# Dilated attention with the first block of each sequence as one step of four head pairs, and five token buffers

**Profile.** One profiled execution on the slowest core, in us unless ns is written; L12 is line 12 of the kernel. 1 busy time (PEld: TensorE's weight loads), 2 busy tenths in 40 slices (PEclk: granted clock), 3 DMA queues, 4 the chain that ended last, 5 costly groups with the idle time before them and its releaser, 6 DMA issues. The chain is left out here.

```text
span 4443.7 us, 65945 instructions
## 1 busy us (share of the span) xinstructions
PE 4009.2 (90%) x24975; PEld 3244.0 (73%) x24975; DVE 2086.1 (47%) x4641; ACT 1436.2 (32%) x3276; POOL 601.0 (14%) x669
## 2 busy tenths in 40 slices
PE   7999999799669799999979859889999979979799
PEld 4777789577558688778857657767777757758687
DVE  5364111167566542111127567632760456657554
ACT  5001344156322310144227522421111466721211
POOL 3021000033020210000012210031430000000100
PEclk8999999999889899999999979999999989989899
DMA  5244221631246422222252325432111133357221
GB/s 190 88 155 135 78 77 62 231 114 56 102 175 221 175 97 73 93 75 77 110 191 100 114 81 209 175 143 84 68 70 67 46 119 104 98 192 265 81 81 62
DMA packets 235565, 525.88 MB, mean 118 GB/s; under 512 B 55118, under 2 KB 105762, under 8 KB 225906
## 3 DMA queue, kind: packets, MB, share of 16 engines
q1 hardware_dynamic: 211634, 440.59, 28.3%
q0 software_dynamic: 23616, 81.06, 5.0%
HBM read 330.43 MB, written 191.13 MB: 117 GB/s over the span
## 5 line engine op out<-in xcount | busy, mean ns | idle before, releaser
L72 PE MATMUL tm_tacc<-tm_tw_hi,hT_hi 128*128 128x384 f32 (+1 forms) x1120 | 414.0, 370 | 18.4 <-DVE tm_tw_lo L906 9.6
L73 PE MATMUL tm_tacc<-tm_tw_lo,hT_hi 128*128 128x384 f32 (+1 forms) x1120 | 409.8, 366 | 0.0
L74 PE MATMUL tm_tacc<-tm_tw_hi,hT_lo 128*128 128x384 f32 (+1 forms) x1120 | 409.7, 366 | 0.0
L72 PE MATMUL tz_tacc<-tz_tw_hi,hT_hi 128*128 128x512 f32 x896 | 359.4, 401 | 5.6 <-POOL tz_tw_lo L935 3.5
L72 PE MATMUL cm_acc<-hT_hi,cm_wb_hi 128*128 128x512 f32 (+1 forms) x912 | 362.1, 397 | 0.0
L74 PE MATMUL tz_tacc<-tz_tw_hi,hT_lo 128*128 128x512 f32 x896 | 355.1, 396 | 0.0
L73 PE MATMUL tz_tacc<-tz_tw_lo,hT_hi 128*128 128x512 f32 x896 | 354.9, 396 | 0.0
L73 PE MATMUL cm_acc<-hT_lo,cm_wb_hi 128*128 128x512 f32 (+1 forms) x912 | 344.3, 378 | 0.0
L74 PE MATMUL cm_acc<-hT_hi,cm_wb_lo 128*128 128x512 f32 (+1 forms) x912 | 344.3, 377 | 0.0
L788 DVE SCALAR_TENSOR_TENSOR tm_ds<-tm_dg,tm_ds 128x512 f32<-128x512 f32 (+1 forms) x40 | 25.6, 639 | 533.6 <-ACT tm_ds L782 533.6
L72 PEld LDWEIGHTS tm_tacc<-tm_tw_hi,hT_hi 128*128 128x128 f32 x1120 | 210.9, 188 | 60.4 <-DVE tm_tw_lo L906 13.9
(11 more groups left out here) (383 smaller groups left out, 8721.5 us busy)
## 6 DMA issues: line engine op xcount, KB each, us to landing
scr_z<-tz_tz SPq DMA_DIRECT2D x112, 256.0 KB
scr_zcm<-cm_zo SPq DMA_DIRECT2D x96, 256.0 KB, 2.0
scr_ztm<-tm_tz SPq DMA_DIRECT2D x68, 256.0 KB, 2.0
scr_xres<-out_x POOLq DMA_DIRECT2D x34, 512.0 KB, 4.2
cm_area<-in_w_ada POOLq DMA_DIRECT2D x64, 256.0 KB, 3.1
scr_z<-out_xn POOLq DMA_DIRECT2D x32, 512.0 KB, 4.9
mo_z<-scr_z SPq DMA_DIRECT2D x16, 1024.0 KB, 5.1
tz_traw<-in_w_in SPq DMA_DIRECT2D x7, 2048.0 KB, 8.7
```

The source lines that it names most:

```text
L72: nc.tensor.matmul(out, ah, bh, start=start, stop=False)
L73: nc.tensor.matmul(out, ah, bl, start=False, stop=False)
L74: return nc.tensor.matmul(out, al, bh, start=False, stop=stop)
```

**Starting point.**

| | before |
|---|---|
| time, median of 3 runs (range) | 4442.22 us (4438.66 to 4449.01) |
| span of the profiled execution | 4443.7 us |
| PE busy, whole span | 4009.2 us (90%) |
| DVE / ACT busy, whole span | 2086.1 us / 1436.2 us |
| dilated attention: first token transpose to last output copy | 3573.3 to 3925.4 us |
| 3600 to 3640 us (first branch): PE / DVE / ACT busy of 40 us | 33.23 / 24.28 / 26.07 us |
| 3840 to 3880 us (third branch): PE / DVE / ACT busy of 40 us | 37.85 / 24.03 / 30.70 us |

**Task.**

```python
DILATIONS = ((128, 1), (512, 4), (2048, 16))
BLK = 128
...
    qs = split(q).reshape(B * r, nb, BLK, H, D)
    kb = split(k).reshape(B * r, nb, BLK, H, D)
    vb = split(v).reshape(B * r, nb, BLK, H, D)
    k_prev = jnp.pad(kb, ((0, 0), (1, 0), (0, 0), (0, 0), (0, 0)))[:, :-1]
    v_prev = jnp.pad(vb, ((0, 0), (1, 0), (0, 0), (0, 0), (0, 0)))[:, :-1]
    kk = jnp.concatenate([k_prev, kb], axis=2)
    vv = jnp.concatenate([v_prev, vb], axis=2)
    scores = jnp.einsum('nbqhd,nbkhd->nbhqk', qs, kk).astype(jnp.float32) * (HEAD_DIM ** -0.5)
...
    scores = jnp.where(valid[None, :, None], scores, NEG)
    m = jnp.max(scores, axis=-1, keepdims=True)
    e = jnp.exp(scores - m)
    den = jnp.sum(e, axis=-1, keepdims=True)
    out = jnp.einsum('nbhqk,nbkhd->nbqhd', (e / den).astype(v.dtype), vv)
    lse = (m + jnp.log(den))[..., 0]
```

**Change tried.** A block at the head of a sequence becomes one step with all four head pairs; the others stay two steps. Four pairs of one 128-key half then fill the same scores bank, transpose banks and tiles that two pairs of two halves fill in an ordinary step. The 96 steps become 75. Token buffers go from three to five, and a token block is loaded five blocks ahead; value blocks three ahead instead of two; the tokens are spread four half blocks ahead instead of three. Output buffers go from three to four.

```diff
-    NS = 2 * NB
+    steps = [(n, pairs) for n, (br, r, c, b) in enumerate(blocks) for pairs in (((0, 1), (2, 3)) if b else ((0, 1, 2, 3),))]
+    NS = len(steps)
+    opens = [[n for n, _ in steps].index(m) for m in range(NB)]
+    ends = [s for s in range(NS) if s + 1 == NS or steps[s + 1][0] != steps[s][0]]
     NU = 2 * NX
-    AHEAD = 3
+    AHEAD = 4
...
-        x = [P.sb(f"x{j}", [128, D]) for j in range(3)]
+        x = [P.sb(f"x{j}", [128, D]) for j in range(5)]
...
-        ot = [P.sb(f"ot{j}", [128, 2, 128]) for j in range(2)]
-        o = [P.sb(f"o{j}", [128, ORW]) for j in range(3)]
+        ot = [P.sb(f"ot{j}", [128, 4, 128]) for j in range(2)]
+        o = [P.sb(f"o{j}", [128, ORW]) for j in range(4)]
...
+        def slots(s):
+
+            n, pairs = steps[s]
+            return [(p, w) for p in pairs for w in halves(n)]
+
+        def spans(s):
+
+            n, pairs = steps[s]
+            w = 128 * len(halves(n))
+            return [(p, w * j // 256, w * j % 256, w) for j, p in enumerate(pairs)]
...
-                    if t >= 3:
-                        sp.wait_ge(x_mm, 2 * t - 4)
-                    sp.dma_start(x[t % 3][:, :], io["z2"][t * 128:(t + 1) * 128, 0:D]).then_inc(ld[t % 3], 16)
+                    if t >= 5:
+                        sp.wait_ge(x_mm, 2 * t - 8)
+                    sp.dma_start(x[t % 5][:, :], io["z2"][t * 128:(t + 1) * 128, 0:D]).then_inc(ld[t % 5], 16)
 
                 def load_v(n):
                     if n >= 5:
-                        sp.wait_ge(pv_mm, 2 * (n - 3))
+                        sp.wait_ge(pv_mm, ends[n - 4] + 1)
                     sp.dma_start(vp[n % 5][:, :], value_rows(n)).then_inc(lv[n % 5], 16)
-                for n in range(3):
+                for n in range(2):
                     load_x(n)
-                for n in range(2):
+                load_v(0)
+                for n in range(2, 5):
+                    load_x(n)
+                for n in range(1, 3):
                     load_v(n)
                 for n in range(NB):
-                    if n + 3 < NX:
-                        load_x(n + 3)
-                    if n + 2 < NB:
-                        load_v(n + 2)
+                    if n + 5 < NX:
+                        load_x(n + 5)
+                    if n + 3 < NB:
+                        load_v(n + 3)
                     if n % 4 == 2 and n // 4 < KC:
                         fw.load(sp, io, raw, n // 4)
                     if n == NB - 8:
                         fw.load_spatial(sp, io)
                     sp.wait_ge(o_ev, n + 1)
-                    sp.dma_start(rows(n), o[n % 3][:, :]).then_inc(out[n % 3], 16)
-                for j in range(3):
-                    sp.wait_ge(out[j], 16 * (NB // 3))
+                    sp.dma_start(rows(n), o[n % 4][:, :]).then_inc(out[n % 4], 16)
+                for j in range(4):
...
                 def scores(s):
-                    n = s // 2
-                    if s % 2 == 0:
+                    n = steps[s][0]
+                    if s == opens[n]:
                         pe.wait_ge(x_ev, 2 * min(n, NX - 1) + 2)
                     if s >= 2:
                         pe.wait_ge(m_ok, s - 1)
-                    hs = halves(n)
-                    for a in range(2):
-                        p = 2 * (s % 2) + a
+                    for p, a, c, w in spans(s):
                         for h in range(2):
-                            last = nc.tensor.matmul(S[h][s % 2][:, 256 * a + 128 * hs[0]:256 * a + 256],
-                                                    queries(h, p, n), keys(h, p, n, hs[0] - 1), start=True, stop=True)
+                            last = nc.tensor.matmul(S[h][s % 2][:, 256 * a + c:256 * a + c + w],
+                                                    queries(h, p, n), keys(h, p, n, halves(n)[0] - 1), start=True, stop=True)
                     last.then_inc(s_mm, 1)
...
+                    for j, (p, w) in enumerate(slots(s)):
+                        at = 128 * pairs.index(p)
+                        for h in range(2):
+                            last = nc.tensor.matmul(OT[64 * h:64 * h + 64, at:at + 128],
+                                                    vp[(n - 1 + w) % 5][:, 128 * p + 64 * h:128 * p + 64 * h + 64], pt[s % 2][:, j // 2, 2 * h + j % 2, :],
+                                                    start=(w == hs[0]), stop=(w == 1), skip_group_check=True)
...
+                    n, pairs = steps[s]
                     pe.wait_ge(ot_ev, s + 1)
-                    if s % 2 == 0 and s >= 2:
-                        pe.wait_ge(o_ev, s // 2)
-                    for a in range(2):
-                        c = 128 * (2 * (s % 2) + a)
-                        last = nc.tensor.transpose(O[:, c:c + 128], ot[s % 2][:, a, :], keep["ident"][:, :])
+                    if s == opens[n] and n >= 1:
+                        pe.wait_ge(o_ev, n)
+                    for j, p in enumerate(pairs):
+                        last = nc.tensor.transpose(O[:, 128 * p:128 * p + 128], ot[s % 2][:, j, :], keep["ident"][:, :])
...
                 def maxima(s):
-                    n = s // 2
+                    n = steps[s][0]
                     dve.wait_ge(s_mm, s + 1)
-                    if s % 2 == 0 and n >= 3:
-                        dve.wait_ge(out[n % 3], 16 * (n // 3))
-                    c0 = 128 * halves(n)[0]
-                    for a in range(2):
-                        if s >= 2:
-                            dve.wait_ge(t_mm[a], s - 1)
+                    if s == opens[n] and n >= 4:
+                        dve.wait_ge(out[n % 4], 16 * (n // 4))
+                    if s >= 2:
+                        dve.wait_ge(t_mm[0], s - 1)
+                        dve.wait_ge(t_mm[1], s - 1)
+                    for p, a, c, w in spans(s):
                         for h in range(2):
-                            c = 512 + 4 * (s % 2) + 2 * a + h
-                            last = nc.vector.tensor_tensor_reduce(out=s_sb[s % 2][:, a, h, c0:256], in0=S[h][s % 2][:, 256 * a + c0:256 * a + 256],
-                                                                  in1=band[:, blocks[n][0], c0:256], scale=-1.0, scalar=HIGHEST, op0=ALU.add, op1=ALU.min,
-                                                                  accum_out=o[n % 3][:, c:c + 1])
+                            m = 512 + 2 * p + h
+                            last = nc.vector.tensor_tensor_reduce(out=s_sb[s % 2][:, a, h, c:c + w], in0=S[h][s % 2][:, 256 * a + c:256 * a + c + w],
+                                                                  in1=band[:, blocks[n][0], 256 - w:256], scale=-1.0, scalar=HIGHEST, op0=ALU.add, op1=ALU.min,
+                                                                  accum_out=o[n % 4][:, m:m + 1])
                     last.then_inc(m_ok, 1)
...
-                    src = T[a][:, :].rearrange("p (a b) -> p a b", b=128)
-                    if len(halves(s // 2)) == 2:
-                        nc.vector.tensor_copy(pt[s % 2][:, a, :, :], src).then_inc(t_ev[a], 1)
-                    else:
-                        nc.vector.tensor_copy(pt[s % 2][:, a, 1::2, :], src[:, 1::2, :]).then_inc(t_ev[a], 1)
+                    nc.vector.tensor_copy(pt[s % 2][:, a, :, :], T[a][:, :].rearrange("p (a b) -> p a b", b=128)).then_inc(t_ev[a], 1)
...
                 def exps(s):
-                    n = s // 2
+                    n = steps[s][0]
                     act.wait_ge(m_ok, s + 1)
-                    c0 = 128 * halves(n)[0]
-                    for a in range(2):
+                    at = spans(s)
+                    for i, (p, a, c, w) in enumerate(at):
                         for h in range(2):
-                            c = 512 + 4 * (s % 2) + 2 * a + h
-                            last = act.activation(s_sb[s % 2][:, a, h, c0:256], s_sb[s % 2][:, a, h, c0:256], ACT.Exp, scale=-1.0,
-                                                  bias=o[n % 3][:, c:c + 1], accum_out=o[n % 3][:, c + 8:c + 9])
-                        last.then_inc(e_ok, 1)
+                            m = 512 + 2 * p + h
+                            last = act.activation(s_sb[s % 2][:, a, h, c:c + w], s_sb[s % 2][:, a, h, c:c + w], ACT.Exp, scale=-1.0,
+                                                  bias=o[n % 4][:, m:m + 1], accum_out=o[n % 4][:, m + 8:m + 9])
+                        if i + 1 == len(at) or at[i + 1][1] != a:
+                            last.then_inc(e_ok, 1)
...
+                    k = len(steps[s][1])
                     act.wait_ge(pv_mm, s + 1)
                     if s >= 2:
                         act.wait_ge(back_mm, s - 1)
-                    act.activation(ot[s % 2][:, :, :], OT[:, 0:256].rearrange("p (a b) -> p a b", b=128), ACT.Copy).then_inc(ot_ev, 1)
+                    act.activation(ot[s % 2][:, 0:k, :], OT[:, 0:128 * k].rearrange("p (a b) -> p a b", b=128), ACT.Copy).then_inc(ot_ev, 1)
...
-                    if s >= 3 and s % 2:
```

(21 more changed lines are left out.)

**Predicted.** It took TensorE to bound the first branch of the dilated attention and a loop through an old output block's store the last; -16.3 + 34 - 4 + 2 = +16 gave 4458 us, within 4445 to 4470, with chance 0.75 of slower.

**Outcome.** New time over old: 1.0057, so slower.

| | before | after |
|---|---|---|
| time, median | 4441.8 us (4438.66 to 4449.01, 4 runs) | 4462.89 us (4460.76 to 4467.99, 4 runs) |
| span of the profiled execution | 4443.7 us | 4459.0 us |
| first token transpose to last output copy | 3573.31 to 3925.41: 352.10 us | 3564.98 to 3942.37: 377.39 us |
| first token transpose to output copy of block 0 | 22.37 us | 25.54 us |
| output copy 0 to 15 (first branch) | 133.41 us | 118.96 us |

The ratio of after to before is 1.0057 (1.0045 to 1.0069): slower. The medians differ by 21.1 us, and the dilated attention alone grows by 25.3 us. The two spans differ by less, 15.3 us, since in the profiled execution of after the attention began 8.3 us earlier and what follows it was 1.7 us shorter, in code that is the same in both kernels.

What follows compares the result with a forecast made beforehand.

Steps and rivals of the forecast that it cites:

- The token loads: First branch of the dilated attention: TensorE's 12 stalls ahead of token transposes, put down to late loads, all go: -16.3 us.
- The third branch: Last attention branch, 16 merged blocks: maxima wait for an old output block's store, 8.2 us a block, 13 times 2.6: +34.
- The small terms: Dilated attention: the other eight merged blocks may save 0.5 us each, -4; one more spread at start, longer drain, +2.

**Why the prediction was right, and where its sizes were off.**

The prediction was 4458 us, slower; measured were 4462.9. It added up three things, all in the dilated attention: the stalls that the earlier token loads save, what the third branch loses, and small terms. Against the attention's 352.1 us before and 377.4 after:

- **The token loads, -16.3 us: right.** The forecast read TensorE's stalls ahead of the token transposes as the token loads, issued too late, though the profile named no releaser. With the five token buffers and the earlier loads alone the attention took 335.6 us, 16.5 less, and the kernel 4427.3 us. The sum of the stalls was the gain because TensorE limits that stage: without them it is busy for 119.1 of 120 us.
- **The third branch, 13 times 2.6 us, +34: right, and the main cause.** The step of the argument was to follow one output buffer through the program order. A block's first maxima wait for the store of the block four before, which had the buffer. ScalarE makes that older block's output copy behind the exponentials of the block just before, and these need that block's maxima. With two steps a block, only the first step's maxima and exponentials stood ahead of the copy, and the second step ran while the store was under way; with one step the whole block's stand ahead of it, and the store's 2.2 us stand in series with 6 us of work on VectorE and ScalarE. The forecast was 8.2 us a block in place of 5.6. After, a turn takes 8.13 us, and from the output copy of block 31 to that of block 44, 13 turns, it is 108.99 us against 73.13 before: +35.9. One of the turns took 10.03 us, since its store came late (4.07 us from the end of the copy to the maxima in place of 2.2).
- The cause is shown from three sides. With a fifth output buffer and nothing else the kernel took 4420.5 us, 42 below the change as made, with the same merged steps. With the output copy moved ahead of the exponentials, still four buffers, most blocks took 6.0 us and the kernel 4444.1. With the third branch's blocks in two steps again the kernel took 4425.0 us.
- **The small terms, -4 and +2: their sum was wrong in sign.** The forecast gave 0.5 us for each of the eight merged blocks that the loop doesn't bind, and +2 for the start and the drain. What is left beside the two large terms is 25.3 + 16.5 - 35.9 = +5.9 us. Against the kernel with the token loads alone it lies in four places: 2.8 us more to the first output copy (25.54 us, not 22.71), 2.9 more from there to copy 15 (118.96, not 116.01), 2.1 more from copy 15 to copy 31 (114.03, not 111.97), and 1.9 less in the three blocks behind the 13 turns, where the forecast had a longer drain. The saving of 0.5 us a block didn't come: in the second branch four blocks, one of them merged, take 28.0 us before and after. There the merged step's fuller transposes save a little, and the copy of the values, now behind eight exponentials and not four, holds TensorE for 1.21 us once per merged block, where it held it 0.68. And where the branches meet, the first merged blocks of the third slow the output copies of the blocks ahead of them: with the third branch in two steps a block, copy 15 to copy 31 takes 107.8 us and not 114.0. With the fifth output buffer it takes 114.0 too, and yet the attention is 6.2 us shorter than with the third branch in two steps; how much of that delay is a loss where the loop binds was not separated. In the attention these small terms, +5.9 in place of -2, make 7.9 of the 9.6 us by which it grew more than the sum; the time as a whole missed by 5 us.

Two rows of the trace of after show the 1.21 us, TensorE's work around one merged block of the second branch (timeline of PE):

```profile
3756.47 0.66 PE L2528 MATMUL br_T<-ident,br_s 128*128 128x128 f32 x4
3758.34 1.09 PE L2544 MATMUL br_OT<-br_pt,br_v 128*64 128x128 f32 x16 [1.21 <-ACT br_ot L2646]
```

Could the lower granted clock have been the cause? In the kernel after it is 0.79 in the third branch, where TensorE is busy for 28 us of 40, and 1.00 with the fifth output buffer, where it is busy for 57 us of 60. The level falls from 2.4 to 1.2 GHz for parts of the branch: 16 matmuls of the values took 1.97 us at 3867.09 and 1.09 us at 3875.22. But the two blocks around these took 8.13 and 8.20 us, so the clock did not set their pace; it followed from the waits. The Trainium skill (TensorE: Matmul & The Clock Gate, "HAM oscillation — how this bites in real kernels") describes a kernel whose waits between bursts throttle TensorE again and again; the trace agrees that a TensorE that waits runs at the lower clock for part of the time (0.79), and in these blocks it costs nothing, because the loop runs over VectorE, ScalarE and the store alone. It does cost where TensorE is in the loop: with the output copy moved ahead of the exponentials, that copy waits for TensorE, and three blocks with matmuls at the lower clock took 6.95 to 7.36 us, where nine others took 6.0.

The store's 2.1 us hardly depend on the kernel: 2.23 us from the copy's end to the maxima before, 2.17 after. The Trainium skill (DMA: Bandwidth & Descriptors, "Anatomy of one DMA — SWDGE (gpsimd) path") gives, for transfers that GpSimd issues, about 2.0 us fixed per transfer, most of it until the last byte is confirmed in its target, plus bytes at 436 GB/s. By that page 264 KB would be an estimate of 2.6 us; the trace has a median of 2.1 from SyncE's queue, so the measurement decides.

**What to carry to other kernels.**

Halving the steps of a block also halves the distance, in program order, between a buffer's last write and its next use: count buffers in steps, and not in blocks. Follow one buffer round (who fills it, behind what in that engine's order, how long its store takes, who waits for it) and add the turn up; where it is longer than the busiest engine's work on that many blocks, one more buffer, or an earlier place for the last write, is worth up to the whole difference, here 42 and about 19 us by the medians. A moved instruction can close a new loop, as the earlier copy did at 6.0 us a block through ScalarE and TensorE, so add that turn up too. A stall for which the profile names no releaser, ahead of an instruction that reads a loaded or stored buffer, is worth a run with one buffer more.

**What the runs showed of the hardware that was not expected.**

The profile named the store as the releaser for the maxima in the kernel before (16 times) and in the kernel with the copy moved ahead of the exponentials (1.69 us), but for 12 waits of 5.2 to 7.1 us in the kernel after it wrote "issue"; that a fifth output buffer took them away shows that they were the store. Blocks of two steps gain from a fourth output buffer: with four, and the other loads of the change, the third branch took 5.39 us a block with hardly any spread and no wait for a store, where three buffers gave 5.5 to 5.9. And the same lower clock of TensorE cost nothing in one order of ScalarE's work (8.13 and 8.20 us a block) and 0.9 to 1.4 us in three blocks of the other.
